# Weights cast on first use and stored from SBUF, instead of DRAM-to-DRAM copies, in a hybrid decoder layer

## The chip, the cores and the metric

The kernel runs on the 8 cores of one Trainium2 chip. Each core works on 4 of the 32 sequences and holds its own copy of all weights; the cores exchange nothing. The metric is the device time of one execution in microseconds, that of the slowest core. The engines are named as in the profile: PE (TensorE), DVE (VectorE), ACT (ScalarE), POOL (GpSimd) and SP (SyncE, which only issues DMAs here).

## The reference, cut to what matters

One decoder layer over sequences of 2048 tokens of width 1024:

```
z  = x @ w_in                                   # 1024 -> 4120 columns
oa = banded_attention(rope(qa), rope(ka), va, window=128, sinks)
o_cmp, p = compressed_attention(qn, mlp(kc), mlp(vc))
o_slc = selected_attention(rope(qn), rope(ksl), vsl, top16(p))
o_win = banded_attention(rope(qn), rope(kw), vw, window=512)
ob = g0 * o_cmp + g1 * o_slc + g2 * o_win
y  = sigmoid(gm0) * (oa @ w_proj_a) + sigmoid(gm1) * (ob @ w_proj_b)
h  = LayerNorm(ALPHA * x + y @ w_out)
out = LayerNorm(ALPHA * h + (silu(h @ w_gate) * (h @ w_up)) @ w_down)
```

All inputs are float32 in DRAM. The matmuls run on bf16 tiles.

## The kernel before, in words

A core takes its 4 sequences one after the other. Each passes through four stages, and PE goes through them in the order of the program.

**Projection** (`phase_p`): V and gates from the weight tile `wv` (matmuls of line L303), then keys and queries from 13 blocks of 128 columns, `w` (L302), rotated by DVE and POOL, and spread over SBUF by many small DMAs that SP issues (`KaT`, `Ksl`, `KwT`, `QaT`). A small MLP with weights `w1k` and `w1v` (L304) compresses keys and values.

**Attention** (`attention`, `mixer_b`): 32 units of the 128-wide window (scores L305), with the last 16 query projections between them (`qb_half`, results spread by DMAs `Qn<-zr` and `Qr<-ro`); then mixer B, whose compressed scores are L306, selected-block scores L307, PV products L311 to L313. Units go through `stream_add`, which keeps two score units ahead of the PV products. POOL adds the branches (`acc`, `otok`), PE transposes the result (L335).

**Merge and output projection** (`phase_cd`, first part): over 4 chunks of 512 tokens (`tc`) and 8 blocks of 128 columns (`fc`), merge gates with `wgm` (L315) and branch projections with `Wpa`, `Wpb` (L314); one chunk later the output projection with `Wout` (L316) and the first LayerNorm, in 34 steps (`c2_step`), 10 of which are left for the next stage. The normalised rows go to a DRAM buffer `hs`.

**FFN** (`phase_cd`, second part): two halves of 1024 tokens. In each, 22 hidden blocks (`hc`) take one `wg` and one `wu` block from a ring of six 256 KB tiles, `ffr` (32 matmuls L317 per block pair), and then 8 token tiles go through `Wd` (L318) and the second LayerNorm. `load_ring(2)` at the top of each `hc` loads the two blocks that are used two `hc` later. The residual rows come back from `hs` into the 8 slots of `H` (`load_h`), and `d_back` adds the last bias and writes `out`.

What sets the order: every engine and every DMA queue runs its instructions in program order, and the class `Sched` puts semaphore waits ahead of an instruction from the buffers that it reads and writes. An instruction that waits therefore holds up all that is behind it on its engine, DMA issues too. Each queue also reuses 16 semaphores in turn, so a DMA is not issued before the DMA 16 places ahead of it in its queue has landed.

Only DMAs issued by POOL change float32 to bf16. Before the change, the first sequence takes its projection weights (`wfm`, `wv`, `w1k`, `w1v`) straight from float32 by POOL, and beside that every weight is copied once from DRAM to DRAM, float32 to bf16, by POOL DMAs: `convert` lists them, and `conv_step` issues one at each `stream_add` of the first sequence's attention. All later loads read the bf16 copies (`wgm_b`, `wg_b` and so on) through SP.

## Time and profile before

| What | Value |
|---|---|
| three timed runs | 5029.25, 5478.37 and 5469.62 us (median 5469.62) |
| the profiled execution | 5073.35 us |
| its span, slowest core (core 3) | 5072.3 us; the 8 cores take 5030.4 to 5072.3 us |
| PE busy | 4366.9 us, 86% of the span |
| DVE, ACT, POOL busy | 1998.0, 1749.0, 984.3 us (39%, 34%, 19%) |
| DMA | 412.98 MB, mean 81 GB/s |
| PE on the chain that ended last | 70% |

The four sequences fill the span one after the other. The gate and up matmuls (L317) are the costliest group with 1268.9 us, and the 71.7 us of idle PE time in front of them is mostly waiting for the ring `ffr`. A queue's bytes are counted on the side that is written, so a cast DMA of 1 MB has read 2 MB.

### The profile page before, as it was taken

How to read it: one execution, taken by the hardware profiler on the slowest of the kernel's cores; microseconds unless marked ns; L12 is line 12 of the kernel's file. 1: busy time of each engine (PE TensorE's matmuls, PEld its weight loads, DVE VectorE, ACT ScalarE, POOL GpSimd, SP SyncE). 2: the span in 40 equal slices, each digit the busy share in tenths (PEclk: the TensorE clock that was granted, in tenths of full speed). 3: DMA queues.
4: the chain of work that ended last, by engine and by line, in shares of the span. 5: the costliest groups of instructions: out<-in, count | busy, mean ns of one | idle time of the engine just before them, and what ended most of it. 6: DMA issues, size and time to landing. Idle time of an engine off the chain costs nothing.

```text
span 5072.3 us, 82132 instructions; the slowest of 8 cores (5030.4 to 5072.3 us)
## 1 busy us (share of the span) xinstructions
PE 4366.9 (86%) x27000; PEld 2129.4 (42%) x27000; DVE 1998.0 (39%) x4848; ACT 1749.0 (34%) x2186; POOL 984.3 (19%) x886
## 2 busy tenths in 40 slices
PE   2753789998997879899997789999899788989998
PEld 1322444443443444444443444444344444444443
DVE  0532445422245444523135544542225544442313
ACT  1133753311114882321122684331111487222111
POOL 1431102101043111101024210210114311110101
PEclk8876999999998999999999999999999999999987
DMA  6379411344321102153331101134432201125220
GB/s 100 75 115 125 57 51 63 107 143 116 92 86 47 43 5 81 71 173 107 105 90 54 63 2 51 67 124 134 116 85 86 69 16 36 58 83 164 103 63 34
DMA packets 195678, 412.98 MB, mean 81 GB/s; under 512 B 32672, under 2 KB 80160, under 8 KB 191136
## 3 DMA queue, kind: packets, MB, share of 16 engines
q1 hardware_dynamic: 171648, 350.63, 21.0%
q0 software_dynamic: 23616, 57.12, 8.4%
q8 instruction: 226, 3.70, 0.3%
q14 instruction: 188, 1.54, 0.1%
HBM read 366.16 MB, written 99.14 MB: 92 GB/s over the span
## 4 chain that ended last, share of the span: by engine, by line
PE 70%; ACT 7%; DMA 6%; DVE 6%; issue 4%; SPq 4%; POOL 1%; another core or an unknown queue 1%; DVEq 0%; POOLq 0%; ACTq 0%
PE bpair L317 24%; PE bpair L318 12%; PE bpair L315 8%; ACT pt L340 6%; PE bpair L316 4%; SPq L156 4%; PE bpair L302 4%; PE bpair L307 4%; PE bpair L314 3%; PE bpair L309 2%; PE bpair L308 2%; PE bpair L335 1%; DMA wu_b<-wu 1%; DMA Qn<-zr 1%; PE bpair L312 1%
## 5 line engine op out<-in xcount | busy, mean ns | idle before, releaser
L317 PE MATMUL bpair<-hT,ffr 128*128 128x512 bf16 x5632 | 1268.9, 389 | 71.7 <-DMA ffr<-wg_b 66.5
L340 ACT ACTIVATE pt<-bpair 128x1024 bf16<-128x1024 f32 (+1 forms) x1016 | 993.0, 1019 | 302.2 <-PE bpair L313 187.7
L317 PEld LDWEIGHTS bpair<-hT,ffr 128*128 128x128 bf16 x5632 | 560.0, 100 | 767.2 <-issue 189.5
L344 DVE TENSOR_TENSOR actf<-sgt,bpair 128x512 bf16<-128x512 f32 x352 | 240.2, 687 | 993.2 <-PE bpair L317 980.4
L318 PE MATMUL bpair<-Wd,actf 128*128 128x512 bf16 x2816 | 625.5, 386 | 0.0
L340 ACT ACTIVATE sgt<-bpair 128x512 f32<-128x512 f32 x352 | 207.8, 596 | 891.7 <-PE bpair L317 877.0
L315 PE MATMUL bpair<-xT,wgm 128*128 128x512 bf16 x2048 | 489.4, 382 | 0.0
L318 PEld LDWEIGHTS bpair<-Wd,actf 128*128 128x128 bf16 x2816 | 279.4, 99 | 344.8 <-issue 54.1
L302 PE MATMUL bpair<-xT,w 128*128 128x512 bf16 x1664 | 394.7, 394 | 19.1 <-DVE t L344 16.6
L307 PE MATMUL bpair<-Qr,Ksl 128*128 128x512 bf16 x1088 | 345.0, 387 | 75.5 <-ACT pt L340 49.3
L344 POOL TENSOR_TENSOR sb_lnst<-sb_lnst,sb_mhalf 128x1 f32<-128x1 f32 x128 | 70.2, 548 | 1683.4 <-DVE sb_lnst L350 1683.4
L344 POOL TENSOR_TENSOR ro<-t,t 128x512 bf16<-128x512 f32 (+1 forms) x192 | 242.6, 1281 | 426.3 <-DVE small L344 249.0
L344 DVE TENSOR_TENSOR tm<-bpair,sg 128x512 f32<-128x512 f32 x256 | 172.9, 690 | 323.0 <-PE bpair L314 139.2
L315 PEld LDWEIGHTS bpair<-xT,wgm 128*128 128x128 bf16 x2048 | 198.4, 98 | 236.1 <-issue 5.8
L340 ACT ACTIVATE H<-H,sb_lnst 128x1024 f32<-128x1024 f32 x64 | 79.4, 1241 | 595.6 <-DVE sb_lnst L351 595.6
L312 PEld LDWEIGHTS bpair<-V,pt 128*128 128x128 bf16 x4352 | 214.4, 98 | 142.5 <-issue 15.0
L364 ACT CAST hbf<-pre 128x1024 bf16<-128x1024 f32 x64 | 66.8, 1044 | 551.7 <-DVE pre L344 551.7
L302 PEld LDWEIGHTS bpair<-xT,w 128*128 128x128 bf16 x1664 | 162.1, 100 | 214.1 <-issue 45.6
L335 PE MATMUL bpair<-sb_ident,otok 128*128 128x128 bf16 x512 | 72.2, 224 | 197.9 <-DVE small L344 105.9
L312 PE MATMUL bpair<-V,pt 128*128 128x65 bf16 x4352 | 236.8, 194 | 5.3 <-DVE tmpo L344 3.2
L340 ACT ACTIVATE sg<-bpair 128x512 f32<-128x512 f32 x256 | 148.5, 597 | 244.5 <-PE bpair L315 227.9
L316 PE MATMUL bpair<-Wout,yT 128*128 128x512 bf16 x1024 | 231.4, 379 | 0.0
(134 smaller groups left out, 4675.9 us busy)
## 6 DMA issues: line engine op xcount, KB each, us to landing
ffr<-wg_b SPq DMA_DIRECT2D x176, 256.0 KB, 2.8
ffr<-wu_b SPq DMA_DIRECT2D x176, 256.0 KB, 2.7
pre<-x SPq DMA_DIRECT2D x64, 512.0 KB, 3.5
hs<-pre SPq DMA_DIRECT2D x64, 512.0 KB, 2.6
H<-hs SPq DMA_DIRECT2D x64, 512.0 KB, 3.5
out<-H SPq DMA_DIRECT2D x64, 512.0 KB, 2.6
Wd<-wd_b SPq DMA_DIRECT2D x88, 256.0 KB, 4.3
xT<-xt POOLq DMA_DIRECT2D x16, 1024.0 KB, 13.6
```

Source lines behind the costliest of these rows:

```text
L156: self.eng[q].dma_start(out=out, in_=in_).then_inc(self.sem[key], 16)
L302: "fm": lambda *a, **k: t.matmul(*a, **k),
L307: "ss": lambda *a, **k: t.matmul(*a, **k),
L312: "pvs": lambda *a, **k: t.matmul(*a, **k),
L314: "c1p": lambda *a, **k: t.matmul(*a, **k),
L315: "c1g": lambda *a, **k: t.matmul(*a, **k),
L316: "c2": lambda *a, **k: t.matmul(*a, **k),
L317: "gu": lambda *a, **k: t.matmul(*a, **k),
L318: "dn": lambda *a, **k: t.matmul(*a, **k),
L335: return self.s.op("pe", lambda: nc.tensor.transpose(out, in_, self.ident[:]), reads + [self.b_const], writes)
L340: return self.s.op("act", lambda: nc.scalar.activation(out=out, in_=in_, func=func, **kw), reads, writes, war)
L344: return self.s.op(eng, lambda: e.tensor_tensor(out=out, in0=in0, in1=in1, op=op), reads, writes, war, out.shape[0])
```

## The change

The DRAM-to-DRAM copies are gone. `load` now keeps for each weight block whether a bf16 copy exists. If not, the block is loaded by POOL from the float32 input, which casts it into the SBUF tile where it is used, and a store of that tile to the bf16 buffer in DRAM is put on a list; the list is flushed on SP with a lag of four loads, at marked points, and before a tile on the list is reused. If a copy exists, SP loads it as before. `wd` is now kept block by block.

Four more things are moved or changed. At the start `wv` is loaded second instead of after `wfm`. The merge-gate blocks and `Wpa`, `Wpb` are loaded by a list `later`, one entry at each `stream_add` of mixer B, and not all ahead of it. The first four ring blocks of the FFN are loaded at chunk 2 of the merge stage and not at the FFN's start. The reloads `load_h(8)` to `load_h(15)` are moved out of `d_back`, from the down projection of the first half into the second half at `hc` 5 to 12, and `d_back(7)` goes to `hc` 1 of the second half. The four bias groups of the compression MLP (`cbias`) use banks 4 to 7 and not bank 6 alone.

```diff
@@ body
-        self.convert("wgm", 16)
...
-        for nm in ("wv", "w1k", "w1v"):
-            self.convert(nm, None)
+        self.stores = []
+        self.later = []
         self.new_xT()
         self.new_w()
         self.load_xT(0, 0)
-        self.load_w(2)
+        self.load_wv()
         for tc in range(1, 4):
             self.load_xT(0, tc)
-        self.load_w(7)
-        self.load_wv()
+        self.load_w(9)
...
-    def load(self, dst, nm, i, b):
-
-        assert self.b_wb[nm][i or 0].w
-        src = self.wb[nm] if i is None else self.wb[nm][i]
-        self.s.dma("sp", (dst, src), reads=[self.b_wb[nm][i or 0]], writes=[b])
...
+        if any(p[2] is b for p in self.stores):
+            self.flush_stores()
+        kept = self.b_wb[nm].get(i)
+        if kept is not None and kept.w:
+            self.s.dma("sp", (dst, part(self.wb[nm])), reads=[kept], writes=[b])
+            return
+        kept = self.b_wb[nm][i] = Buf(nm)
+        self.s.dma("pool", (dst, part(self.dr[nm])), writes=[b])
+        self.stores.append((part(self.wb[nm]), dst, b, kept))
+        self.flush_stores(4)
+
+    def flush_stores(self, n=0):
+        while len(self.stores) > n:
+            out, src, b, kept = self.stores.pop(0)
+            self.s.dma("sp", (out, src), reads=[b], writes=[kept])
...
@@ phase_p
         self.load_w(4)
+        self.flush_stores()
...
-                    bk = self.banks[6]
+                    bi = 4 + 2 * kv + hc
+                    bk = self.banks[bi]
...
@@ stream_add
-        self.conv_step()
+        if self.later:
+            self.later.pop(0)()
...
@@ pref_c
-        self.load_wgm(range(6))
+        for fc in range(6):
+            self.later.append(lambda fc=fc: self.load_wgm([fc]))
+        self.later.append(lambda: self.load(self.Wpa[:], "wpa", None, self.b_wp[0]))
+        self.later.append(lambda: self.load(self.Wpb[:], "wpb", None, self.b_wp[1]))
+        self.later.append(lambda: self.flush_stores())
...
@@ phase_cd
         for tc in range(4):
+            if tc == 2:
+                load_ring(4)
...
         def d_back(t):
             self.ln_back(H[:, t % 8, :], b_H[t % 8], l2b, b_l2)
             s.dma("sp", (dr["out"][sq, t * 128:(t + 1) * 128, :], H[:, t % 8, :]), reads=[b_H[t % 8]], writes=[])
-            if t < 8:
-                load_h(t + 8)
...
-        load_ring(4)
+        self.flush_stores()
...
-                        s.dma("sp", (Wd[:, i, :], self.wb["wd"][:, i, :]), reads=self.b_wb["wd"], writes=[b_wd[i]])
+                        self.load(Wd[:, i, :], "wd", i, b_wd[i])
...
-                elif not last:
+                else:
+                    if hc == 1:
+                        d_back(7)
+                    if 5 <= hc < 13:
+                        load_h(hc + 3)
+                if half == 1 and not last:
...
-            d_back(8 * half + 7)
+            if half == 0:
+                self.flush_stores()
+            else:
+                d_back(15)
```

Three places show how the instructions move. The first is POOL in the first sequence, at the end of the window units: `ro` are rotated queries, `Qr` the padding of a query buffer, and names ending in `_b` the bf16 copies in DRAM. Before:

```order
L344 TENSOR_TENSOR ro_20_119<-t_12_111,t_13_112 128x512
L344 TENSOR_TENSOR ro_21_120<-t_14_113,t_15_114 128x512
L370 MEMSET Qr_41_1356 64x2048
L156 DMA wgm_b<-wgm 16x8192 x4
L344 TENSOR_TENSOR ro_22_121<-t_12_111,t_13_112 128x512
L344 TENSOR_TENSOR ro_23_122<-t_14_113,t_15_114 128x512
L370 MEMSET Qr_41_1356 64x2048
L156 DMA wpa_b<-wpa 32x16384
L156 DMA wpb_b<-wpb 32x16384
L156 DMA wout_b<-wout 64x16384
L156 DMA wg_b<-wg 16x8192
```

The same place after the change, up to the first additions of mixer B:

```order
L344 TENSOR_TENSOR ro_20_131<-t_12_123,t_13_124 128x512
L344 TENSOR_TENSOR ro_21_132<-t_14_125,t_15_126 128x512
L370 MEMSET Qr_42_1406 64x2048
L344 TENSOR_TENSOR ro_22_133<-t_12_123,t_13_124 128x512
L344 TENSOR_TENSOR ro_23_134<-t_14_125,t_15_126 128x512
L370 MEMSET Qr_42_1406 64x2048
L156 DMA wgm_2802<-wgm 128x1024 x8
L344 TENSOR_TENSOR acc_58_1423<-acc_58_1423,tmpo_60_1425 128x256
L344 TENSOR_TENSOR otok_52_1416<-acc_58_1423,tmpo_61_1426 128x256
```

The copies are gone from the window units; the casting loads of `wgm` stand behind the last of them.

The second place is POOL in the first sequence, where the FFN's first half begins: `sb_lnst` and `pre` belong to the first LayerNorm. Before:

```order
L344 TENSOR_TENSOR pre_74_7817<-pre_74_7817,ln1g_7806 128x1024
L344 TENSOR_TENSOR sb_lnst<-sb_lnst,sb_mhalf 128x1
L344 TENSOR_TENSOR pre_75_7818<-pre_75_7818,ln1g_7806 128x1024
L344 TENSOR_TENSOR sb_lnst<-sb_lnst,sb_mhalf 128x1
L344 TENSOR_TENSOR pre_76_7819<-pre_76_7819,ln1g_7806 128x1024
```

After:

```order
L156 DMA ffr_86_7761<-wg 128x1024
L156 DMA ffr_87_7762<-wu 128x1024
L344 TENSOR_TENSOR sb_lnst<-sb_lnst,sb_mhalf 128x1
L156 DMA Wd_9894<-wd 128x1024
L156 DMA ffr_82_7757<-wg 128x1024
L156 DMA ffr_83_7758<-wu 128x1024
L344 TENSOR_TENSOR pre_74_7741<-pre_74_7741,ln1g_7727 128x1024
L156 DMA Wd_9894<-wd 128x1024
L156 DMA ffr_84_7759<-wg 128x1024
L156 DMA ffr_85_7760<-wu 128x1024
```

In this one half of the first sequence the ring and `Wd` come through POOL as casting loads, between POOL's LayerNorm instructions; their stores to `wg_b`, `wu_b` and `wd_b` stand on SP.

The third place is SP in each sequence, at the turn from the first half's down projection to the second half. Before:

```order
L156 DMA out<-H_9952 128x1024
L156 DMA H_9952<-hs 128x1024
L156 DMA out<-H_9952 128x1024
L156 DMA H_9952<-hs 128x1024
L156 DMA ffr_83_9943<-wg_b 128x1024
L156 DMA ffr_84_9944<-wu_b 128x1024
L156 DMA ffr_85_9945<-wg_b 128x1024
L156 DMA ffr_86_9946<-wu_b 128x1024
L156 DMA ffr_87_9947<-wg_b 128x1024
```

After:

```order
L156 DMA out<-H_9897 128x1024 x7
L156 DMA ffr_82_7757<-wg_b 128x1024
L156 DMA ffr_83_7758<-wu_b 128x1024
L156 DMA ffr_84_7759<-wg_b 128x1024
L156 DMA ffr_85_7760<-wu_b 128x1024
L156 DMA out<-H_9897 128x1024
L156 DMA ffr_86_7761<-wg_b 128x1024
```

The reloads of `H` have left this place, and the eighth `out` stands behind four ring loads.

## Rows read from the trace of the kernel before

**Rows 1.** The head of the page: span, instructions, the cores.

```profile
span 5072.3 us, 82132 instructions; the slowest of 8 cores (5030.4 to 5072.3 us)
```

**Rows 2.** Single lines on PE, sequence 0 then 1: duration ns, first and last start us.

```profile
L305 PE MATMUL bpair<-QaT,KaT x62: 378/379/634, 211.6 to 341.4; 128*128 128x512 bf16 x62
L306 PE MATMUL bpair<-Qn,sb_kcmp x32: 376/378/634, 349.8 to 677.0; 128*128 128x512 bf16 x32
L315 PE MATMUL bpair<-xT,wgm x512: 376/379/631, 703.1 to 930.1; 128*128 128x512 bf16 x171
...
L305 PE MATMUL bpair<-QaT,KaT x62: 378/379/634, 1540.9 to 1628.8; 128*128 128x512 bf16 x62
L306 PE MATMUL bpair<-Qn,sb_kcmp x32: 376/377/380, 1632.6 to 1875.9; 128*128 128x512 bf16 x32
L315 PE MATMUL bpair<-xT,wgm x512: 376/379/634, 1902.1 to 2129.2; 128*128 128x512 bf16 x171
```

**Rows 3.** Stages: us, busy PE, PEld, DVE, ACT, POOL (x), PEclk, DMA share, GB/s.

```profile
376.00:530.00 154.00, 69.92 (x723) 40.37 (x723) 38.70 (x159) 64.63 (x67) 29.36 (x53) 0.73 1.00 126
938.00:1108.00 170.00, 169.72 (x807) 77.75 (x808) 48.24 (x76) 40.97 (x59) 11.58 (x8) 0.99 0.48 156
```

**Rows 4.** Waits in 212 to 350, then 350 to 703 us: total us, times, longest.

```profile
ACT zr L364 <- DMA Qn<-zr: 57.3, 4, 41.3
...
PE bpair L335 <- POOL otok L344: 67.2, 4, 43.6
POOL w1v_b L156 <- DMA wd_b<-wd: 52.5, 1, 52.5
```

**Rows 5.** PE's waits for the ring: whole span, sequence 0, sequence 3.

```profile
PE bpair L317 <- DMA ffr<-wg_b: 66.5, 8, 14.3
...
PE bpair L317 <- DMA ffr<-wg_b: 19.5, 2, 14.3
...
PE bpair L317 <- DMA ffr<-wg_b: 9.9, 2, 7.1
```

**Rows 6.** Timeline of the turn between the halves, sequence 0: start us, us, what.

```profile
1189.74 0.34 SPq L156 DMA_DIRECT2D out<-H  x1
1192.30 1.87 POOL L156 DMA_DIRECT2D xT<-xt  x2
...
1205.59 0.47 SPq L156 DMA_DIRECT2D ffr<-wg_b  x1
```

**Rows 7.** The chain that ended last, FFN of sequence 0: start us, us, what.

```profile
938.28 9.15 PE bpair L317 x32
...
958.24 6.91 PE bpair L317 x32
...
1205.59 8.28 DMA ffr<-wg_b
1214.11 140.70 PE bpair L317 x640
```

**Rows 8.** Timeline of the start: start us, us, what, [idle before, releaser].

```profile
52.98 13.89 PE L303 MATMUL bpair<-wv,xT 128*128 128x408 bf16 x64 [52.98 <-DMA wv<-wv]
53.58 0.54 POOL L156 DMA_DIRECT2D sb_dmask<-dmask  x1 [42.38 <-DMA sb_ident<-ident]
...
99.31 1.28 ACT L340 ACT_TABLE_LOAD   x1 [99.31 <-DMA sb_esink<-sinks]
103.74 14.11 PE L303 MATMUL bpair<-wv,xT 128*128 128x408 bf16 x64 [36.87 <-ACT gates L340]
```

**Rows 9.** SP's query DMAs, sequences 0 and 1; landing of four casting loads at 170.

```profile
179.40 40.66 SPq L156 DMA_DIRECT2D QaT<-ro  x64
...
1510.82 40.85 SPq L156 DMA_DIRECT2D QaT<-ro  x64
...
DMA to landing us min/median/max: 4.0/5.5/6.8
```

**Rows 10.** DMA queues in 10 to 52, then 938.28 to 1108.4 us: packets, MB, share.

```profile
q0 software_dynamic: 4975, 6.68, 111.0%
...
q1 hardware_dynamic: 12099, 26.21, 47.5%
```

More of the change, by code:

```diff
@@ L410, in body @@
         bc = self.b_const
-        self.first = True
         self.hs = self.nc.dram_tensor("hs", [S, D], F32, kind="Internal").ap()
@@ L510, in load_w @@
                 b = Buf("w", spans=span(off, 2048))
-                i = self.w_todo.pop(0)
-                if self.first:
-                    self.s.dma("pool", (t[:], self.dr["wfm"][i]), writes=[b])
-                else:
-                    self.load(t[:], "wfm", i, b)
+                self.load(t[:], "wfm", self.w_todo.pop(0), b)
                 self.wq.append((t, b))
@@ L520, in load_wv @@
         self.b_wv = Buf("wv", spans=span(M_RING, 6528))
-        if self.first:
-            self.s.dma("pool", (self.wv[:], self.dr["wv"]), writes=[self.b_wv])
-        else:
-            self.load(self.wv[:], "wv", None, self.b_wv)
+        self.load(self.wv[:], "wv", None, self.b_wv)
     def next_w(self):
@@ L606, in phase_p @@
             nm = ("w1k", "w1v")[i]
-            if self.first:
-                s.dma("pool", (w1[i][:], dr[nm]), writes=[b_w1[i]])
-            else:
-                self.load(w1[i][:], nm, None, b_w1[i])
+            self.load(w1[i][:], nm, None, b_w1[i])
         for tt_ in range(NT):
@@ L1075, in pref_c @@
         self.Wpb = self.at("Wpb", M_WP + 8192, [128, 4, D], BF16)
-        self.b_wp = Buf("wp", spans=span(M_WP, 16384))
-        self.s.dma("sp", [(self.Wpa[:], self.wb["wpa"]), (self.Wpb[:], self.wb["wpb"])],
-                   reads=self.b_wb["wpa"] + self.b_wb["wpb"], writes=[self.b_wp])
-        self.load_wgm(range(6))
+        self.b_wp = [Buf("wp%d" % i, spans=span(M_WP + 8192 * i, 8192)) for i in range(2)]
+        for fc in range(6):
[3 more added lines that the diff above has]
+        self.later.append(lambda: self.flush_stores())
     def load_wgm(self, fcs):
@@ L1112, in phase_cd @@
         b_wout = Buf("wout", spans=span(M_WOUT, 16384))
-        while self.conv:
-            self.conv_step()
-        self.first = False
+        while self.later:
+            self.later.pop(0)()
         self.load_wgm(range(6, 8))
@@ L1152, in c1 @@
                     self.mm("c1p", bk[2 * i + 1][:], Wp[:, k, fc * 128:(fc + 1) * 128], self.OT[:, 4 * i + k, ts_],
-                            k == 0, k == 3, [b_wp, self.b_OT[2 * i + k // 2][tc]], [bb[2 * i + 1]])
+                            k == 0, k == 3, [b_wp[i], self.b_OT[2 * i + k // 2][tc]], [bb[2 * i + 1]])
                 self.act(sg[i], bk[2 * i][:], AF.Sigmoid, [bb[2 * i]], [b_sg[i]])
@@ L1202, in c2_step, with load_ring @@
                 f(t)
+        ring_off = [M_RING + 2048 * i for i in range(4)] + [M_RING2 + 2048 * i for i in range(2)]
+        ring = [self.at("ffr%d" % i, ring_off[i], [128, 8, 128], BF16) for i in range(6)]
+        b_ring = [Buf("ffr%d" % i, spans=span(ring_off[i], 2048)) for i in range(6)]
+        blocks = [(nm, hc) for _ in range(2) for hc in range(NHC) for nm in ("wg", "wu")]
+        nb = 0
+        def load_ring(n):
+            nonlocal nb
+            for _ in range(n):
+                if nb < len(blocks):
+                    nm, hc = blocks[nb]
+                    self.load(ring[nb % 6][:], nm, hc, b_ring[nb % 6])
+                    nb += 1
         for tc in range(4):
+            if tc == 2:
+                load_ring(4)
             for fc in range(8):
@@ L1211, in phase_cd @@
         act = self.at("actf", M_ACT, [128, NHC, 1024], BF16)
-        ring_off = [M_RING + 2048 * i for i in range(4)] + [M_RING2 + 2048 * i for i in range(2)]
-        ring = [self.at("ffr%d" % i, ring_off[i], [128, 8, 128], BF16) for i in range(6)]
-        b_ring = [Buf("ffr%d" % i, spans=span(ring_off[i], 2048)) for i in range(6)]
         Wd = self.at("Wd", M_WD, [128, NHC, D], BF16)
@@ L1223, in phase_cd @@
         b_l2 = Buf("ln2", spans=span(M_LN2, 8192))
-        blocks = [(nm, hc) for _ in range(2) for hc in range(NHC) for nm in ("wg", "wu")]
-        nb = 0
-        def load_ring(n):
-            nonlocal nb
-            for _ in range(n):
-                if nb < len(blocks):
-                    nm, hc = blocks[nb]
-                    self.load(ring[nb % 6][:], nm, hc, b_ring[nb % 6])
-                    nb += 1
         def load_h(t):
```

30 lines of the change are left out of this document (7 added, 23 removed).

## The prediction, made before the changed kernel ran

> **What bounds the kernel now.** I read the head of the page first, for the time to be explained: 5072.3 us on the slowest core [rows 1], in an execution of 5073.35 us. Of the three runs shown one took 5029.25 and two about 5470, so their median, 5469.62, lies 8% above the execution that the profile explains. Which of the two lengths an execution takes is nothing that the trace of a single one shows; the sum below is made for executions like those of 5029 and 5073 us.
>
> Next I read single lines of PE, to cut the span into stages and to lay sequence 0 beside sequence 1, which does the same arithmetic without copies. From the first window score (L305) to the first compressed score (L306) sequence 0 takes 349.8 - 211.6 = 138.2 us and sequence 1 1632.6 - 1540.9 = 91.7; mixer B, from there to the first merge gate (L315), takes 353.3 against 269.5 us [rows 2]. So sequence 0 loses 130 us in attention. The stage view says to what: from 376 to 530 us the DMA engines are 100% busy, moving only 126 GB/s, while PE works 69.92 of 154 us [rows 3]. The waits say how it reaches PE: ACT stands 41.3 us for `Qn<-zr` to land behind the copies, POOL stands 52.5 us ahead of one copy for the semaphore of the `wd` copy, and PE waits 67.2 us for `otok` additions queued behind it [rows 4].
>
> The other loss is in all sequences: PE waits 66.5 us in eight pieces for ring blocks [rows 5], two per sequence, 19.5 us in sequence 0, 9.9 in sequence 3, so 37.1 in the two between. At the turn between the halves SP must issue `out` and a reload of `H`, which waits for that `out`, before it comes to the ring; the ring load is issued at 1205.59 us, 16 us after the seventh `out` [rows 6]. Elsewhere PE itself is the bound: one hidden block is 32 matmuls in 6.91 us [rows 7].
>
> **Start.** `wv` now lands early, so PE's first 64 matmuls move forward from 52.98 us. That buys nothing: they fill the eight PSUM banks, and the next ones wait for ACT, whose first instruction comes at 99.31 us behind a chain of constant loads that starts when `ident`, last of the weight loads in POOL's queue, has landed [rows 8]. As many weight bytes stand ahead of `ident` as before, and now stores compete with them: `wv` and five `w` blocks, 0.84 + 5 x 0.262 = 2.15 MB. SP's queue moved 26.21 MB in 47.5% of 170.1 us, so 324 GB/s when busy [rows 10], which makes 6.6 us. Cost: 6.6 us, bounds 0 (the stores fit into gaps) to 13 (twice that).
>
> **Projection and window units of sequence 0.** SP's query DMAs pace this part: 64 of `QaT` take 40.66 us in sequence 0 and 40.85 in sequence 1, without gaps [rows 9]. From the first `QaT` to mixer B sequence 1 takes 1632.6 - 1510.8 = 121.8 us, sequence 0 349.8 - 179.4 = 170.4 [rows 2, 9]; without copies sequence 0 should take 121.8, a gain of 48.6. But eight stores now stand on SP just ahead of `QaT`, and the last four wait for casting loads to land. Such loads landed in 4.0 to 6.8 us with nothing beside them [rows 9]; now 2.6 MB of stores compete (8 us at 324 GB/s). SP's delay, behind which the rotated queries, the `zr` copies and so PE are queued, is 1 to 11 us; I take 7. The `cbias` banks I cost at nothing: PE passes the four groups sooner and then meets the bank of the next projection, with DVE's same backlog ahead of it. Gain up to mixer B: 48.6 - 6.6 - 7 = **35 us**.
>
> **Mixer B of sequence 0.** 353.3 - 269.5 = 83.8 us are the excess. New are 14 casting loads on POOL at the start of mixer B, which wait for the last query tiles to be read and hold the `acc` and `otok` additions behind them; after that SP has only stores to do. I take 3 us for it, bounds 0 and 10. Gain **81 us**.
>
> **Merge stage of sequence 0.** `Wout` and four `wgm` blocks are now cast, 3.15 MB at the 6.68 MB in 42 us that POOL's queue moved at the start, 159 GB/s [rows 10], so 20 us, beside 3 MB of plain loads (9 us). `Wout` is wanted one chunk into the stage, 8 x 24 matmuls or 41 us by the 6.91 us for 32 [rows 7]. Cost 2, bounds 0 and 10.
>
> **First FFN half of sequence 0.** This is where the change pays. 62 blocks (40 of the ring, 22 of `Wd`) must be cast within the half, 16.3 MB at 159 GB/s = 102 us. Storing 66 blocks takes 17.3 MB at 324 GB/s = 53 us. What SP moved there besides ring and `Wd`, 26.2 - 64 x 0.262 = 9.4 MB, takes 29 us. Sum 184 us of a full set of DMA engines, where PE needs 170 less 2 at low clock, 168. So 16 us must show as waits for `ffr`, in `hc` 10 to 15, where each `hc` takes four casts. I take 15, since two `hc` of lookahead hide a little. Bounds: 0, if casts and stores overlap better than separately measured; 51, if the casts go at the 126 GB/s of the copies [rows 3], which makes 137 + 53 + 29 = 219. POOL's own waits are harmless: its wait for a ring slot ends when PE leaves the previous `hc`, and the LayerNorm steps queued behind it are wanted one or two `hc` later.
>
> A rule of the Trainium skill speaks against exactly this. DVE is busy 48.24 us of the 170 in this half [rows 3]. The page SBUF — State Buffer, in SBUF: two separate sides, says that a DMA issued from GpSimd cannot get its descriptors written while DVE runs a copy in a two-port mode. By that rule the time would be that of rival (c) below; by the rows' rate it is the 15 us above. No row here shows such a standstill, and the same page excepts `tensor_tensor`, which is most of DVE's work here.
>
> **Ring loads in all sequences.** The first four blocks are loaded half a stage earlier, and at the turn no reload of `H` stands ahead of the ring. So all eight waits go, 66.5 us, and the low clock after each: 9.15 - 6.91 = 2.2 us after the first, 140.70 - 20 x 6.91 = 2.5 after the second [rows 7], 4.7 per sequence; I take 17 for all, since sequence 3 waits half as long. What is late next is the last LayerNorm of the half, whose ACT step stands ahead of the first `silu`: under 1 us of PE each time, 4 in all. The two `xT` casts that POOL issues at 1192.30 [rows 6] now meet the ring loads rather than the reloads; if they hold the ring as long as the reloads did, up to 40 us stay. The moved reloads of `H` are wanted nine `hc` later. Gain 83 - 4 = **79 us**.
>
> **Sum.** 35 + 81 - 2 - 15 + 79 = 178 us, so 5073 - 178 = 4895 for an execution like the profiled one and 4851 for one like that of 5029 us. I forecast the middle, rounded: **4875 us**. With all costs at the low ends (SP 1, all else 0) the gain is 47.6 + 83.8 + 83 = 214, from 5029: 4815. At the high ends it is 24.6 + 73.8 + 43 - 10 - 51 = 80, from 5073: 4993.
>
> **Rivals.**
> (a) *Given back in the first half.* The casts go at 126 GB/s or below and 50 to 100 us of the half come back as waits for `ffr`: 4910 to 4960. For it: the DMA engines are already 48% busy there [rows 3] and the cast rate is half the plain one. Against: in those copies DRAM was also the target.
> (b) *The turn stays.* The `xT` casts, not SP's order, hold the ring: 40 us remain, 4915. For it: the ring load at 1205.59 took 8.28 us [rows 7]. Against: PE has two blocks, 13.8 us, in hand, and the load is issued earlier.
> (c) *The casting loads stand still while DVE works*, in the first half of sequence 0: DVE is busy 48 of its 170 us [rows 3], so 48 more, 4923. For it: POOL, which writes these loads into the queue, has never had them here. Against: POOL's other casting loads landed in 4.0 to 6.8 us in a stage where DVE was rotating queries [rows 9]. The Trainium skill's rule above would be the reason.
> (d) *The change does not do what it says: sequence 0 is slow for another reason than its copies*, a first pass being slow as such. Then only 79 - 17 = 62 us are gained: 4990. Against it stand the waits that name the copies [rows 4].
> (e) *Slower.* The casting loads starve the first half. To end 2% above 5073 the half must lose 178 + 15 + 101 = 294 us, so last 462 us: 21 us per `hc` and, with blocks fetched two `hc` ahead, over 40 us from issue to landing. Then 5175. The rows show 4.0 to 6.8 us on an idle queue [rows 9], and 42.38 us only for a load behind 7 MB of others [rows 8]; at most one `hc` of four blocks is queued here.
>
> **How the numbers follow.** Forecast 0.60 (its own range 4815 to 4935), (a) 0.16, (b) 0.08, (c) 0.04, (d) 0.09, (e) 0.03. The range that leaves out (e), (d) and the forecast's tails is 4815 to 4975. About 2% is what a measurement of this kernel can tell from no change. The forecast, (b), (c) and most of (a) are faster by more, 0.85; (d) and the rest of (a) within it, 0.12; (e) slower, 0.03.
>
> **What will show it.** In sequence 0 of the changed kernel: mixer B about 270 us long and no wait of PE for `otok` over 5 us; the restart of L303 near 110 us although its first half begins before 25; the DMA engines over 90% busy in the first FFN half, with waits for `ffr` of about 15 us, late in it. In sequences 1 to 3: no PE wait for `ffr` over 3 us. I am wrong if the cast rate is far from 159 GB/s, if SP's stores ahead of `QaT` cost more than 11 us, or if a steadier PE is granted a lower clock.

## The result, and the profile after

The changed kernel takes 4866 to 4871 us, the kernel before 5029 to 5032 beside it: a ratio of 0.968 with a 95% interval of 0.9657 to 0.9704, so about 160 us or 3.2% less. In some executions of either kernel the cores of one die run at a lower clock and end 2 to 11% later (that is what made the 5469.62 of the prediction's first paragraph); from here on, times are executions in which no die does, or the span of the longest of the four cores of such a die (*span* below, the median over all such dies: 5027.8 us before, 4866.7 after). The forecast of 4875 us is 4 to 9 us from these times. Its base was poorly known, though: it stood midway between 4895 and 4851, and counted from 5029, as like executions must be, the sum said 178 us where 160 were gained.

The head of the page of the changed kernel, with engine lines (busy us, share, instructions), the queues and the costliest group (busy us, mean ns, idle before it):

```profile
span 4869.6 us, 82285 instructions; the slowest of 8 cores (4842.0 to 4869.6 us)
PE 4304.5 (88%) x27000; PEld 2112.4 (43%) x27000; DVE 2004.3 (41%) x4848; ACT 1746.9 (36%) x2186; POOL 989.3 (20%) x891
...
HBM read 327.79 MB, written 99.14 MB: 88 GB/s over the span
...
L317 PE MATMUL bpair<-hT,ffr 128*128 128x512 bf16 x5632 | 1229.9, 380 | 24.5 <-DMA ffr<-wg 17.3
```

Single lines of PE on the slowest core of the changed kernel, sequence 0 (duration ns, first and last start); the answer to [rows 2]:

```profile
L305 PE MATMUL bpair<-QaT,KaT x62: 377/379/634, 221.1 to 307.4; 128*128 128x512 bf16 x62
L306 PE MATMUL bpair<-Qn,sb_kcmp x32: 376/377/634, 313.7 to 564.2; 128*128 128x512 bf16 x32
L315 PE MATMUL bpair<-xT,wgm x512: 376/379/379, 590.3 to 815.5; 128*128 128x512 bf16 x171
L317 PE MATMUL bpair<-hT,ffr x1408: 376/379/634, 818.5 to 1246.0; 128*128 128x512 bf16 x176
L318 PE MATMUL bpair<-Wd,actf x704: 379/379/379, 1018.3 to 1321.9; 128*128 128x512 bf16 x176
```

Each difference of two starts is a stage. Mixer B (L306 to L315) now takes 276.6 us instead of 353.3, and begins 36.1 us earlier. The first FFN half, L317 to the first L318, grew: 199.8 us, where [rows 3] had 170. (Beside it only the way to the first window score grew, by 9.5 us.) Over the eight cores of this execution the half lasts 196.4 to 202.6 us, 199.7 on average, against 169.7 to 170.5 before.

Waits of PE on the changed kernel (total us, times, longest): the first three over the whole span, then the ring's in 818.5 to 1018.3.

```profile
PE bpair L303 <- ACT gates L340: 78.1, 4, 75.5
PE bpair L335 <- DVE small L344: 72.3, 49, 3.6
PE bpair L335 <- DVE OT L366: 65.5, 71, 1.8
```

```profile
PE bpair L317 <- DMA ffr<-wg: 17.3, 7, 4.7
PE bpair L317 <- DMA ffr<-wu: 6.6, 7, 2.4
```

The `otok` wait of [rows 4], 67.2 us, is gone, and so are all eight ring waits of [rows 5], which named `wg_b`; those that are left name `wg` and `wu`, the casting loads, and stand in this one half. The turn of [rows 6, 7] now shows as one unbroken run of the 704 matmuls of the second half. The timeline of PE there (start us, us):

```profile
1079.77 14.62 PE L318 MATMUL bpair<-Wd,actf 128*128 128x512 bf16 x67
1094.22 152.11 PE L317 MATMUL bpair<-hT,ffr 128*128 128x512 bf16 x704
1246.17 9.01 PE L318 MATMUL bpair<-Wd,actf 128*128 128x512 bf16 x41
```

The start of the changed kernel, PE's timeline, the answer to [rows 8]: `wv` begins at 18.73 us, and the restart still waits for ACT until 111.17.

```profile
18.73 7.22 PE L303 MATMUL bpair<-wv,xT 128*128 128x408 bf16 x32 [18.73 <-DMA wv<-wv]
28.29 7.36 PE L303 MATMUL bpair<-wv,xT 128*128 128x408 bf16 x32 [2.33 <-DMA xT<-xt]
111.17 12.61 PE L303 MATMUL bpair<-wv,xT 128*128 128x408 bf16 x64 [75.52 <-ACT gates L340]
```

The first FFN half cut into quarters (us, busy us of PE, PEld, DVE, ACT, POOL with instructions, PEclk, DMA share, GB/s), and its two main queues (packets, MB, share of the 16 engines):

```profile
818.50:868.00 49.50, 49.50 (x244) 22.95 (x243) 22.80 (x35) 15.33 (x20) 16.19 (x20) 1.00 0.85 190
868.00:918.00 50.00, 46.81 (x226) 21.14 (x225) 15.04 (x23) 15.29 (x21) 16.48 (x25) 0.97 1.00 208
918.00:968.00 50.00, 36.37 (x157) 14.80 (x156) 6.88 (x10) 5.53 (x10) 10.05 (x19) 0.97 1.06 215
968.00:1018.30 50.30, 42.66 (x189) 18.30 (x188) 7.57 (x11) 7.16 (x12) 4.22 (x8) 0.97 0.99 255
```

```profile
q0 software_dynamic: 8928, 16.26, 56.8%
q1 hardware_dynamic: 12450, 26.96, 40.4%
```

PE is never idle in the first quarter and loses 13.6 of 50 us in the third, where the DMA engines are full. POOL's casts took 56.8% of 199.8 us, 113.5 us for 16.26 MB (143 GB/s); SP's transfers 80.7 us. Together 194 of 199.8 us: DMA has become this stage's bound. (These shares add up the times of packets; as the 1.06 of the third quarter shows, a full stretch can read a little over 1.)

### The profile page after: what moved, and what is told of

It is laid out like the page before. It is cut to its first block, busy times and chain, and to the rows that moved or that the text cites. A ratio compares the mean times of both kernels' runs of the same rounds, so it can differ in the third digit from the quotient of the medians.

```text
span 4869.6 us, 82285 instructions; the slowest of 8 cores (4842.0 to 4869.6 us)
## 1 busy us (share of the span) xinstructions
PE 4304.5 (88%) x27000; PEld 2112.4 (43%) x27000; DVE 2004.3 (41%) x4848; ACT 1746.9 (36%) x2186; POOL 989.3 (20%) x891
## 4 chain that ended last, share of the span: by engine, by line
PE 71%; ACT 8%; DMA 5%; SPq 5%; DVE 5%; issue 4%; POOL 1%; DVEq 0%; POOLq 0%; ACTq 0%
PE bpair L317 23%; PE bpair L318 12%; PE bpair L315 9%; ACT pt L340 7%; SPq L156 5%; PE bpair L316 5%; PE bpair L302 4%; PE bpair L307 4%; PE bpair L314 4%; PE bpair L309 2%; PE bpair L308 2%; PE bpair L335 1%; DMA ffr<-wu 1%; PE bpair L312 1%; DVE pre L344 1%
## 5 line engine op out<-in xcount | busy, mean ns | idle before, releaser
L317 PE MATMUL bpair<-hT,ffr 128*128 128x512 bf16 x5632 | 1229.9, 380 | 24.5 <-DMA ffr<-wg 17.3
L317 PEld LDWEIGHTS bpair<-hT,ffr 128*128 128x128 bf16 x5632 | 549.7, 98 | 691.0 <-issue 38.7
L318 PE MATMUL bpair<-Wd,actf 128*128 128x512 bf16 x2816 | 609.1, 379 | 0.0
L315 PE MATMUL bpair<-xT,wgm 128*128 128x512 bf16 x2048 | 488.8, 382 | 0.0
L318 PEld LDWEIGHTS bpair<-Wd,actf 128*128 128x128 bf16 x2816 | 275.5, 98 | 332.2
L315 PEld LDWEIGHTS bpair<-xT,wgm 128*128 128x128 bf16 x2048 | 198.3, 98 | 236.0 <-issue 5.8
L344 POOL TENSOR_TENSOR pre<-pre,ln1g 128x1024 f32<-128x1024 f32 x64 | 163.9, 2560 | 293.7 <-ACT pre L340 293.7
```

What stands on the lines that cost most here:

```text
L315: "c1g": lambda *a, **k: t.matmul(*a, **k),
L317: "gu": lambda *a, **k: t.matmul(*a, **k),
L318: "dn": lambda *a, **k: t.matmul(*a, **k),
L344: return self.s.op(eng, lambda: e.tensor_tensor(out=out, in0=in0, in1=in1, op=op), reads, writes, war, out.shape[0])
```

## The experiments

Two accounts of the lost 30 us of the first half were put against each other first: that the DMA engines have too much to move (theory 1), or that the order of the queues, with stores four loads late and SP waiting for landings, is at fault (theory 2). A third, that the casts are late in themselves, came after the first four runs. Beside that, the change was run in two parts, and the start's chain of constants taken away. Lengths of the half are those of the profiled core, unless the text says that they are means of the eight cores of the same execution.

### The two parts apart

`turn_only` is the kernel before with the ring's and the residual's moves alone; the main lines of its edit:

```
+            if tc == 2:
+                load_ring(4)
...
-            if t < 8:
-                load_h(t + 8)
...
-        load_ring(4)
...
+                    if hc == 1:
+                        d_back(7)
+                    if 5 <= hc < 13:
+                        load_h(hc + 3)
```

> The kernel before, with one part of the change alone: the first four ring blocks are loaded at the third token chunk of the merge stage, the last LayerNorm of the first half is done in hidden block 1 of the second, and the reloads of H stand at hidden blocks 5 to 12. The copies inside DRAM stay. By the prediction's term the ring waits go in all sequences: 79 us; by the sequence period measured in the two kernels (1197.9 against 1178.5) 19.4 us per sequence, 78 us, so 5030 becomes 4952 to 4955. The rival that the turn waits went because the copies went (which can hold for sequence 0 alone): under 25 us.

Measured: span 4944.3, 83 us less than before (5027.8), a little more than the 79 expected; one execution of 4947.6 us. PE waits for `ffr` nowhere in its span, with the copies inside DRAM still there. The rival, that the turn's waits went because of the copies, falls.

`turn_undone` is the changed kernel with the other part alone:

```
-            if tc == 2:
-                load_ring(4)
...
-        self.flush_stores()
+        load_ring(4)
...
-                    if hc == 1:
-                        d_back(7)
-                    if 5 <= hc < 13:
-                        load_h(hc + 3)
...
+            d_back(8 * half + 7)
```

(`d_back` also reloads `H` again for `t < 8`.)

> The changed kernel, with its other part undone: the ring's first four blocks are loaded at the start of the FFN again, and the reload of H stands again right behind the out that it waits for, at the turn. If the two parts of the change add up, the ring waits come back in every sequence: 19.4 us by the sequence periods of the two kernels (1197.9 against 1178.5), so 76 to 79 us in all, 4870 becomes 4946 to 4949. If in sequence 0 the turn is free in any case now (other work late in its first half gives POOL and SP time), 57 to 60 us.

Measured: span 4959.8, 93 us above the changed kernel (six of the seven dies behind it end at 4952 to 4962 us, one at 4989; the ratio of whole executions to the kernel before, 0.9892 with an interval of 0.9774 to 1.001, is unclear by itself). So the moves are worth 83 us without the casts and 93 with them, and the casts 68 and 78 us; the parts do not quite add, by 10 us, where single dies of the kernel before end at 5012 to 5048. One thing that differs stands in the waits of the whole span and the timeline of sequence 0 of this run (core 0):

```profile
PE bpair L317 <- DMA ffr<-wg_b: 53.7, 7, 13.0
PE bpair L317 <- DMA ffr<-wg: 34.0, 10, 15.3
```

```profile
834.03 2.72 PE L317 MATMUL bpair<-hT,ffr 128*128 128x512 bf16 x6 [15.26 <-DMA ffr<-wg]
```

Seven waits for stored blocks are back. The eighth, at the start of sequence 0's first half, is now a wait for a cast, and lasts 15.26 us, where it lasted 19.5 - 14.3 = 5.2 before [rows 5]: at this place the early ring load is worth 10 us more when the blocks must be cast. That this is the whole of the difference is not shown: the other seven waits are 7.6 us shorter than in the kernel before (53.7 against 66.5 - 5.2).

### The first FFN half: stores, order, bytes

`wd_late` puts the 22 stores of `Wd` off to the second half (the second piece of the diff stands in its hidden blocks), `lag1` shortens the lag of the stores:

```
+        if nm == "wd":
+            self.late.append((part(self.wb[nm]), dst, b, kept))
+            return
...
+                    for _ in range(2):
+                        if hc >= 2 and self.late:
+                            out, src, b, kept = self.late.pop(0)
+                            s.dma("sp", (out, src), reads=[b], writes=[kept])
```

```
-        self.flush_stores(4)
+        self.flush_stores(1)
```

> The changed kernel, with the 22 stores of Wd blocks (5.8 MB) put off from the first FFN half of sequence 0 to its second half, two per hidden block from hc 2 on. Theory 1 (the 31.8 us that the first half of sequence 0 loses are DMA throughput: 194 us of full DMA engines in 199.8 us): 5.8 MB at 334 GB/s leave, so the half falls from 199.8 to about 183 us and the kernel by about 17 us, to 4854. Theory 2 (the order of the queues, the lag of four stores and SP's waits for landings cost it): the half changes by under 5 us, since the ring blocks' stores stay as they are. No wait should appear in the second half, whose DMA engines are half idle.

> The changed kernel, with each store issued one casting load later instead of four. Theory 2 (a ring slot comes free late because its store is issued four casts late): waits for ring blocks in the first FFN half of sequence 0 shrink and the half is over 8 us shorter than 199.8. Theory 1 (DMA throughput): the same bytes move, 199.8 within 3 us, and the kernel within 5 us of 4870.

Measured: `wd_late` 193.1 us for the half, span 4860.5; `lag1` 196.4 us, span 4871.2. By the eight cores the half lasts 190.3 us in `wd_late` (186.4 to 193.1) and 195.2 in `lag1` (194.5 to 196.4), where the changed kernel has 199.7. `lag1` speaks against theory 2, which asked for over 8 us: POOL's waits for stores of the ring fall (`wg_b<-ffr` and `wu_b<-ffr` together from 24.3 to 8.4 us), and PE's waits for casts stay at 22.7 us (23.9 with the lag of four). Four stores fewer fall into the half, too, 62 of 66. But `wd_late` gives theory 1 only 6.7 of its 17 us (9.4 by the eight cores). Its windows, the whole half first, show why:

```profile
823.30:1016.40 193.10, 176.98 (x811) 78.68 (x810) 52.21 (x79) 43.28 (x62) 46.95 (x71) 0.95 0.92 197
871.00:921.00 50.00, 45.25 (x216) 20.55 (x215) 15.29 (x25) 14.24 (x19) 16.40 (x24) 0.93 0.90 173
921.00:971.00 50.00, 43.04 (x179) 18.31 (x178) 7.55 (x11) 6.83 (x12) 11.67 (x22) 0.88 1.05 211
```

Over the half there is room now (0.92), but in the stretch where four casts fall on each hidden block the DMA engines are still full.

`no_stores` takes every bf16 copy away (the arithmetic is the same):

```
-        kept = self.b_wb[nm].get(i)
-        if kept is not None and kept.w:
-            self.s.dma("sp", (dst, part(self.wb[nm])), reads=[kept], writes=[b])
-            return
-        kept = self.b_wb[nm][i] = Buf(nm)
         self.s.dma("pool", (dst, part(self.dr[nm])), writes=[b])
-        self.stores.append((part(self.wb[nm]), dst, b, kept))
-        self.flush_stores(4)
```

> The changed kernel without any bf16 copy: each weight is cast by POOL's queue whenever it is used, in all four sequences, and nothing is stored. Theory 1 (the first half of sequence 0 is short of DMA throughput): without the 17.3 MB of stores the half needs 114 us for its casts and 29 for the rest, under 168, so it lasts 170 to 173 us in every sequence, and the kernel gains the 27 to 30 us of sequence 0 less what the casts cost elsewhere: 4840 to 4860. Theory 3 (what is late there are the casts themselves, which land in 10 us and stand behind one another and behind ring slots on POOL's one queue, not the stores): the waits for ring blocks stay in sequence 0 and come in sequences 1 to 3 too, 10 to 30 us each, so 4890 to 4960.

Measured: span 4931.0, 64 us slower than the changed kernel, and 49.4 + 5.9 us of waits for casts in the whole span: on the time, theory 3 is right. Yet the first half of sequence 0 falls to 179.2 us (180.0 by the eight cores), so that stores make up 20 of the 30 us. The waits that are left, from the timeline of PE, and the queues of `no_stores` in 900 to 950 us:

```profile
904.69 1.89 PE L317 MATMUL bpair<-hT,ffr 128*128 128x512 bf16 x8 [1.10 <-DMA ffr<-wg]
...
917.74 9.41 PE L317 MATMUL bpair<-hT,ffr 128*128 128x512 bf16 x32 [4.32 <-DMA ffr<-wg]
```

```profile
q0 software_dynamic: 3457, 6.29, 82.0%
```

and where POOL issued the casts around it:

```profile
895.50 0.53 POOL L156 DMA_DIRECT2D ffr<-wg  x1 [4.04 <-PE bpair L317]
899.08 0.54 POOL L156 DMA_DIRECT2D ffr<-wu  x1 [3.05 <-PE bpair L317]
899.61 1.06 POOL L156 DMA_DIRECT2D Wd<-wd  x2
902.40 0.53 POOL L156 DMA_DIRECT2D ffr<-wg  x1 [1.73 <-PE bpair L317]
```

The `wg` that PE wants at 913.4 and gets at 917.74 was issued at 895.50, as soon as PE had freed its slot, and took 22 us to land; no store exists. It lands late because casts in front of it, two of `Wd` per hidden block, move at 6.29 MB in 82% of 50 us, 153 GB/s: four of 0.262 MB take 6.8 us, and a hidden block lasts 6.9. This is neither latency nor order alone, but a bunch that leaves no room.

`stores_late` keeps nothing of the first half's ring and stores `Wd` and all ring blocks in the second:

```
-                    self.load(ring[nb % 6][:], nm, hc, b_ring[nb % 6])
+                    self.load(ring[nb % 6][:], nm, hc, b_ring[nb % 6], keep=nb >= 44)
```

(with `wd_late`'s edit, `keep=False` a cast without a store, and the list flushed at the end of either half's hidden blocks.)

> The changed kernel, with no store in the first FFN half of sequence 0: its ring blocks are cast and not kept, and cast once more and stored in the second half, where the stores of Wd stand too, two per hidden block from hc 2 on. The second half then carries 11.5 MB of casts and 17.3 MB of stores more, 133 us of DMA beside 300 us of PE. Theory 1: the first half falls from 199.8 to 170 to 175 us, the second stays at 227 (no waits) and the kernel falls by 25 to 30, to 4840. Theory 3 (the casts themselves are late): the first half stays above 185, and the second gets waits for ring blocks of its own, so no gain, 4865 to 4900.

Measured: the first half 181.9 us, between the bounds of the two theories, and span 4872.1, as theory 3 said: no gain. The 18 us come back in the second half, whose ring waits are in the timeline:

```profile
1119.30 30.10 PE L317 MATMUL bpair<-hT,ffr 128*128 128x512 bf16 x126 [5.35 <-DMA ffr<-wg]
1156.85 23.19 PE L317 MATMUL bpair<-hT,ffr 128*128 128x512 bf16 x94 [7.46 <-DMA ffr<-wg]
```

The expectation's "300 us of PE" was my error: loads are issued in the 152 us of hidden blocks alone, and 133 us of DMA beside what is there anyway made a second full stage (DMA share 0.92).

Three runs then separate total and bunch. `wd_even` evens out the casts of `Wd`; `spread` does this too, stores `Wd` in the down projection, where no weights are loaded, and stores only `wg` in the first half (`wu` is cast again and stored in the second); `spread_bunched` is `spread` with the order of the change.

```
-                    for i in ([hc] if hc < 10 else [2 * hc - 10, 2 * hc - 9] if hc < 16 else []):
+                    for i in {14: [14, 15], 17: [18, 19]}.get(hc, [hc + (hc > 14) + (hc > 17)] if hc < 20 else []):
```

```
-                    self.load(ring[nb % 6][:], nm, hc, b_ring[nb % 6])
+                    self.load(ring[nb % 6][:], nm, hc, b_ring[nb % 6], keep=nm == "wg" or nb >= 44)
...
             for t in range(8 * half, 8 * half + 8):
                 j = t % 8
+                for _ in range(3):
+                    if self.late:
+                        out, src, b, kept = self.late.pop(0)
+                        s.dma("sp", (out, src), reads=[b], writes=[kept])
```

> The changed kernel, with the casting loads of Wd spread evenly over the first FFN half of sequence 0 (one per hidden block, two at hidden blocks 14 and 17) instead of two per hidden block at 10 to 15. Total theory (casts, stores and the rest together need more DMA time than PE has, 194 us against 168): the same bytes move, so the half stays within 5 us of 199.8 and the kernel within 6 of 4870. Bunching theory (the second Wd cast of hidden blocks 10 to 15 stands ahead of the ring blocks on the same queue, and that alone makes them late): 8 to 15 us less, 4855 to 4862.

> As wd_even, and the stores taken to where the DMA engines idle: Wd is stored in the down projection of the first half, three per token tile, and of the ring blocks only wg is stored in the first half; wu is cast once more and stored in the second. Then the first half asks for 114 us of casts, 17.6 of stores and 29 of the rest, 161 where PE has 168, the second for about 113 where PE has 152. Total theory: the first half lasts 170 to 174 us, the second 152 without a wait, the kernel falls by 26 to 30, to 4840 to 4844. If casts are late by themselves however many they are (no stores at all left the half at 179 us): the first half 178 to 185, and waits for wu in the second half, so 4850 to 4865.

> Spread, with Wd cast again in the original order, two blocks per hidden block at 10 to 15: the fourth corner of stores (in the half or moved out of it) by order (bunched or even). The half lasted 199.8 us with both as changed, 192.7 with the even order alone (7 us of which came back as a wait at the turn), 175.6 with both. If the total of bytes alone counts, 170 to 178 us here too and the kernel stays at 4840 to 4848. If the bunch counts by itself (four casts, 1.05 MB, take 7.3 us at 143 GB/s, and one store 0.8, where a hidden block lasts 6.9 us), 180 to 186 us and the kernel takes 4850 to 4856.

The table has means of the eight cores of each profiled execution; the whole FFN is counted from the first L317 to the last L318 of sequence 0.

| Sequence 0, us: first half, whole FFN (span of the kernel) | `Wd` bunched | `Wd` even |
|---|---|---|
| stores as in the change | 199.7, 503.4 (4866.7) | 192.7, 502.2 (4876.5) |
| stores moved out | 184.1, 488.4 (4852.1) | 175.1, 479.1 (4843.7) |

The halves of single cores lie at 196.4 to 202.6, 190.0 to 196.9 (even alone), 180.9 to 188.1 (stores alone) and 174.0 to 176.4 us (both). The profiled cores of `wd_even` and `spread_bunched` (first start of L317 to first start of L318):

```profile
L317 PE MATMUL bpair<-hT,ffr x1408: 376/379/631, 822.1 to 1250.5; 128*128 128x512 bf16 x176
L318 PE MATMUL bpair<-Wd,actf x704: 379/379/379, 1014.8 to 1326.5; 128*128 128x512 bf16 x176
...
L317 PE MATMUL bpair<-hT,ffr x1408: 376/379/634, 818.4 to 1234.2; 128*128 128x512 bf16 x176
L318 PE MATMUL bpair<-Wd,actf x704: 379/379/379, 1006.5 to 1310.2; 128*128 128x512 bf16 x176
```

`spread` keeps 5.3 us of waits in the first half, and its second half runs without one (first the first half, then the hidden blocks of the second):

```profile
820.10:995.70 175.60, 169.16 (x795) 77.62 (x809) 52.35 (x79) 43.35 (x62) 47.98 (x73) 0.99 0.92 196
1071.70:1223.50 151.80, 151.06 (x691) 68.85 (x704) 34.53 (x51) 27.28 (x45) 16.21 (x25) 1.00 0.71 169
```

Both count. Evening the order alone gives the half 7 us, where the total theory allowed 5 and the bunching theory asked for 8 to 15. But all its bytes still move, and a wait for `wg_b` at the turn, 6.4 us on the profiled core, takes most of it back: the whole FFN is 1 us shorter, and the kernel gains nothing, as the total theory said (its span rests on one execution). Moving stores alone gives the half 16 us; the bunch then holds 9 more, which the even order gives back. The bunching theory's 180 to 186 us for `spread_bunched` and its 4850 to 4856 held; the profiled core, with 188.1 us, is the slowest of its eight. `spread` itself was expected at 170 to 174 us and 4840 to 4844: the half is 1 us over that, and the span within it. Against the kernel before, `spread` has a ratio of 0.9633 (0.9602 to 0.9663).

### The start

`const_free` lets the start's constants go their own ways:

```
+        s.dma("sp", [(self.sel_bias[:], dr["sel_bias"]), (self.b1[:, 0:2], dr["b1k"]), (self.b1[:, 2:4], dr["b1v"]),
+                     (self.esink[:], dr["sinks"])], writes=[bc])
+        self.act(self.esink[:], self.esink[:], AF.Exp, [bc], [bc])
+        self.memset(self.mhalf[:], -0.5, [bc])
         self.new_xT()
...
-        s.dma("pool", (self.ident[:], dr["ident"]), writes=[bc])
+        const("pool", (self.ident[:], dr["ident"]))
```

(and so for the other constants: `const` gives each its own buffer, and `bc` waits for all.)

> The changed kernel, with the constants of the start freed of one another: sel_bias, the biases b1 and the sinks come first on SP's queue, the exponent of the sinks and the constant -0.5 are made at once, and the loads left on POOL's queue no longer wait for one another. If ACT's chain of constant loads holds the start, as the prediction says, PE restarts (L303) not at 111 us but near 40 to 50 and the kernel is 60 to 70 us shorter, about 4805. If the landing of weights holds it (L303 needs w blocks behind 7 MB on POOL's queue), the restart comes at 85 or later and the gain is under 25 us.

Measured: span 4809.5, 57 us less than the changed kernel, a little under the 60 to 70 expected (five of the six dies behind it end at 4807 to 4816 us, one at 4849). The start of PE on core 4, and a later line:

```profile
28.06 5.68 PE L303 MATMUL bpair<-wv,xT 128*128 128x408 bf16 x32 [0.69 <-DMA xT<-xt]
34.76 5.68 PE L303 MATMUL bpair<-wv,xT 128*128 128x408 bf16 x32 [1.02 <-ACT gates L340]
```

```profile
L306 PE MATMUL bpair<-Qn,sb_kcmp x32: 376/377/616, 256.8 to 509.2; 128*128 128x512 bf16 x32
```

The 75.52 us wait has become 1, and mixer B begins at 256.8 instead of 313.7 us. ACT's chain of constants, not the landing of weights, held the start, as the prediction said. It also said that therefore an early `wv` "buys nothing". `free_wv_late` asks whether the reason is right, by putting `wv` back behind the `w` blocks in `const_free` (the list of stores is flushed behind the rotation constants):

```
-        self.load_wv()
+        self.load_w(2)
...
-        self.load_w(9)
+        self.load_w(7)
+        self.load_wv()
```

> Const_free with wv put back where the kernel before has it, behind the nine w blocks on POOL's queue. The prediction held that an early wv buys nothing, because ACT's constants hold the start. If that is the reason, it must buy something once they don't: L303 then begins near 50 us instead of 18.8 and what follows moves by 20 to 32 us, so the kernel takes 4830 to 4842 against 4809 of const_free. If the rotation constants, which land near 105 us in any case, hold what follows, under 8 us.

Measured: span 4831.5, so 22 us more; L303 starts at 58.70 us. Where ACT doesn't hold the start, the early `wv` is worth 22 us: it bought nothing only because of the chain.

### Together

`best` joins `const_free` and `stores_late`, `best2` `const_free` and `spread`.

> The changed kernel with the constants of the start freed of one another (62 us less up to mixer B in the run of that alone) and with no store in the first FFN half of sequence 0. If the two gains add: 4870 - 62 - 25 to 30, so 4778 to 4783 by theory 1; by theory 3 only the first, 4808.

> Spread and const_free together. If their gains add (62 of the start, 26 to 30 of the first half): 4778 to 4784. If the first half keeps 10 us or so of late casts: 4790 to 4800.

Measured: `best` span 4818.2, ratio 0.9584 (0.9542 to 0.9625): 9 us above `const_free` alone, so `stores_late` gives nothing here either. `best2` span 4790.4, executions of 4792 to 4805 us, ratio 0.9539 (0.9506 to 0.9571): the fastest, some 76 us under the changed kernel. It falls 4 us short of the sum of its parts (57 + 23), and its first half is no better than in `spread`:

```profile
L317 PE MATMUL bpair<-hT,ffr x1408: 376/379/631, 763.6 to 1168.1; 128*128 128x512 bf16 x176
L318 PE MATMUL bpair<-Wd,actf x704: 379/379/379, 940.4 to 1244.1; 128*128 128x512 bf16 x176
```

## Why the prediction came out as it did

Two steps of the prediction failed: the base from which the gain was taken off, and the price of the casts in the first FFN half. Taken by its terms, from starts of PE in the two profiled executions (forecast first, then measured):

| Term | Forecast | Measured |
|---|---|---|
| up to mixer B | +35 | +36.1 |
| mixer B | +81 | +76.7 |
| merge, without its ring wait | -2 | +1.8 |
| first FFN half, low clock aside | -15 | -32 |
| ring loads, all sequences | +79 | +84 |
| sum | +178 | +167 |

(The last ring figure: 5.2 us at the end of the merge stage and 2.2 of low clock behind it, 18.4 from the first L318 of sequence 0 to its last, where 1108.4 to 1430.4 became 1018.3 to 1321.9, and 19.4 in each of three more sequences, whose period was 1197.9 before and 1178.5 after, both from the last L318 of sequence 0 to that of sequence 2; for sequence 3, where the low clock named below hides it, the 19.4 is carried over.) From 5029, 167 us give 4862 us, 5 to 9 under what was measured. The profiled execution of the kernel before was longer by another 36 us, which no term explains: its slowest core had a granted clock of 0.83 in 4790 to 4970 us, where core 4 of the same execution had 1.00 (us, busy us of PE, PEld, DVE, ACT, POOL, PEclk, DMA share, GB/s; core 3, then core 4):

```profile
4790.00:4970.00 180.00, 175.88 (x677) 73.12 (x677) 30.74 (x45) 25.09 (x42) 0.00 (x0) 0.83 0.23 68
...
4790.00:4970.00 180.00, 175.87 (x816) 79.42 (x814) 40.11 (x62) 29.16 (x47) 8.14 (x5) 1.00 0.25 74
```

- **The base** was the first step that failed. The forecast took the middle of 5029 and 5073 us as if both were what the kernel does; 5073 held some 40 us of low clock, which a changed kernel may or may not meet again: from the last L318 of sequence 2 to that of sequence 3 the slowest core takes 1232.9 us, cores 4 to 7 take 1188.2 to 1192.4. Cores 2 and 3 were granted 0.81 from about 4820 us to their end, with PE busy as before, while cores 0 and 1 of the same die had 1.00 up to 5000 us. Cores 4 to 7 of the very same execution, at 5030.4 to 5037.7 us, would have told. That the 4875 lies so close to the time is luck in part: two errors cancel, 22 us too much base, against 18 too much gain.
- **The first FFN half** is the term that was mis-sized: 15 us forecast, 32 measured, inside its bounds of 0 and 51. (The 51 is itself added up wrongly: 16.3 MB at 126 GB/s take 129 us, not 137, so 43.) The mechanism and SP's share were right, the place nearly (the waits begin at hidden block 10, as forecast, and end at 20, not 15): 53 + 29 = 82 us forecast for SP's transfers, 80.7 measured. The step that failed is the price of the casts, 102 us at 159 GB/s, where they took 113.5 us, 143 GB/s. The prediction mixed two measures: SP's 324 GB/s are bytes by the time of packets, and the 159 are 6.68 MB by 42 us of the clock. By the time of packets the 111.0% of [rows 10] make 46.6 us, so 143 GB/s already there. With it the sum is 114 + 53 + 29 = 196 us, and 28 us must show as waits. The rest is that the sum let DMA use all of the half's time. In the first 50 us it is only 85% busy; POOL's loads wait there and later, 70.8 us in the half, for PE to leave a ring slot, and idle DMA time doesn't come back when four casts a block stand at 10 to 15. The experiments show bytes and order at work: `spread` takes out both and leaves 175 of the 200 us.
- **Up to mixer B** was right by terms of which two were off and cancel. The restart moved 7.4 us (6.6 forecast), to 111.17 us. SP's first `QaT` moved from 179.40 to 187.82, so eight stores ahead of it cost 8.4 - 7.4 = 1.0 us, not 7. From there to mixer B are 125.9 us, not the 121.8 of [rows 2, 9]: 44.5 us of the 48.6 that the copies cost came back.
- **Mixer B** kept 7.1 us over the 269.5 of sequence 1, where 3 were forecast; PE waits there 5.6 us once for DVE's `small` at L335. What makes DVE late I did not test.
- **The ring loads** went as forecast, in `turn_only` (83 us) also by themselves. The `xT` casts that rival (b) feared hold nothing: no ring wait is left in sequences 1 to 3.
- **The banks of `cbias`**: the trace shows the mechanism that was forecast. PE passes the four groups in 1.5 us instead of 16.4, and then waits 10.8 us for `sb_cbias` at the next projection. That they cost and buy nothing is not shown, since no run moves them alone; from the restart to the first window score PE takes 109.9 us, 107.9 before.
- **Rival (a)**, 50 to 100 us given back: not as changed. It was right in kind, since DMA did become the bound. **Rival (c)**, casting loads that stand still while DVE works, falls: in 840 to 868 us, where DVE is busy 42% of the time, the casts move at 153 GB/s (2.63 MB in 61.2% of 28 us) and PE waits for nothing; in 918 to 968 us, where most waits are, DVE is busy 14% and the casts move at 146 (5.21 MB in 71.3% of 50 us). The Trainium skill's warning in SBUF — State Buffer, in SBUF: two separate sides, that copies of DVE in a two-port mode keep GpSimd's loads from being described, is not seen here; `tensor_tensor`, which the page excepts, is most of what DVE does in this stage (39.4 of 52.3 us). **Rival (d)** falls: mixer B of sequence 0 lasts 353.3 us and, in `turn_only`, 348.0 with the copies, 276.6 and, in `turn_undone`, 277.2 without them, whichever way the ring is loaded.

## What to carry to other kernels

Before adding up gains, find the base: compare the slowest core with the other cores of the same execution, and leave out low clock that they don't show. Take the rates of all queues by one measure before adding their times. A byte total spread over a stage is a lower bound; lay demand beside PE's pace block by block, since a load that waits for a slot can't use earlier idle time. And where one chain holds a stage, say "buys nothing" with its condition: with ACT's constants freed, the early `wv` was worth 22 us, and freeing them (57 us) more than any tuning of the casts (23). And read a stage on all cores: on single cores of one execution the half of `spread_bunched` lasts 180.9 to 188.1 us, a range nearly as wide as the 9 us that the order is worth.

## What the runs showed of the hardware that was not expected

A cast takes more than twice the DMA time of a plain transfer, and its rate hardly hangs on what runs beside it. By bytes over the time of packets, casts went at 143 GB/s at the start, where nothing else moved [rows 10], at 150 in the first half of `no_stores` (17.31 MB in 64.4% of 179.2 us), at 153 in its full stretch, and at 143 beside stores, against 334 for plain transfers in the same half (26.96 MB in 80.7 us). Casting each weight at every use, with no copy at all, is 64 us slower here than storing it once. And the even order of the casts is worth 1 us of sequence 0's FFN while all stores stand in the half, but 9 once they are moved out: the two edits are worth 1 and 15 us apart, and 24 together. Last, the clock can fall on part of a die: cores 2 and 3 of the kernel before fell to a granted clock of 0.81 beside die mates at 1.00.
